# Where an MoE layer's down weights are issued from: SyncE's common queue, or ScalarE's queue behind an eviction

## The chip, the cores and the metric

The kernel runs on one core of a Trainium2 chip. The metric is the device time of the whole program in microseconds. The profile's span runs from the first to the last instruction of one profiled execution; that execution's own time is a little longer than the span.

## The reference, cut to what matters

The model has two layers. Each has a mixing half (three head groups, an output projection) and a hierarchical MoE over 512 tokens of width 1024: 32 experts, each token sent to two of them, the hidden width 512. All is float32.

```python
def expert_block(args):
    rows, e = args
    xb = x_pad[rows]
    return (jax.nn.silu(xb @ w_gate[e]) * (xb @ w_up[e])) @ w_down[e]
```

The rows of an expert are weighted by the router and added to the residual. w_gate and w_up are 1024 x 512 for each expert, w_down is 512 x 1024: 2 MiB each, so 6 MiB for an expert and 192 MiB for a layer, read once.

## The kernel before, in words

**Buffers.** Nine slots of 2 MiB in SBUF hold the weights of three experts: expert e has its gate weights in slot 3(e%3), up weights in the next, down weights in slot 3(e%3)+2. The first twelve experts have a fourth gate slot ("tenth", in two pieces). `slot_tile` names them; in the profile they appear as `ring`, `raw_qd`, `hbuf` and `ninth_slot`.

**TensorE** goes, for each e, through `gate_up(e+1)` (L928, L929, 16 pairs of matmuls), `hidden(e)` (four transposes, L945), `pick_part` (tokens of a later group, L920, up to e=26; two dummy matmuls for e from 27 to 29), and `down(e)` (L958, L960, 8 pairs). `gate_up(e)` waits for the gate and up weights of e and counts semaphore "gu"; `down(e)` waits for the down weights of e and counts "dn". At the end `combined(b)` (L982) multiplies the rows of the last two experts, kept in SBUF, into PSUM, eight matmuls for each of four token blocks.

**ScalarE** goes, for each e, through `gate_exp(e+1)` (L1314, a tanh of the gate), `picked` (L1307), and `rows(e)` (L1321), which evicts the down product into `y_sb` once "dn" has reached e+1 and the store of expert e-2 is out.

**GpSimd** waits for each eviction and scatters the rows of expert e to DRAM (L2100, experts 0 to 29, called LATE). When all are stored, it gathers rows by token in eight indirect DMAs (L2110); VectorE adds them weighted to x (L1877, twice for each block) and then the combined block (L1882). The order on VectorE is: gathered block 0, gathered 1, combined 0, gathered 2, combined 1, and so on.

**SyncE** issues the weight transfers, in one queue and in the order of its program. For experts 0 to 2 they are issued one by one as buffers come free. After that, step e of the loop (L486 to L495) waits until `gate_up(e-3)` is done, issues gate weights (of e+1 up to step 13, none in step 14, of e from step 15), then the up weights of e, then, through `down_weights(e-1)`, waits until `down(e-4)` is done and issues the down weights of e-1. The last, of expert 31, follow by themselves. So from step 15 the queue holds gate e, up e, down e-1, gate e+1, and so on; it ends gate 30, up 30, down 29, gate 31, up 31, down 30, down 31. After it comes the small parameter pack of the next layer, and after the gathers the next layer's input projection weights.

Nothing else issues a large transfer in the MoE stage: ScalarE issues one 64 KB load at the program's start, GpSimd the scatters and gathers.

Of the kernel before, what the change touches and what calls it, by code (L numbers as in the profile page):

```python
# [39 lines left out]
NE = 32  # L40
# [46 lines left out]
def trunk(nc, x_in, w_in, w_out, pack, s5p, gains, wg, wu, wd, consts, out):  # L87
    ctx = ExitStack()
    with ctx:
# [3 lines left out]
        def sem(name):  # L93
            return ctx.enter_context(nc.semaphore(name))
# [155 lines left out]
        def load_w_in(sp, layer, i):  # L250
# [42 lines left out]
            dn="PE: down", ye="ACT: expert rows evacuated", cb="PE: weighted selections turned, rows combined",  # L293
# [17 lines left out]
        slots = [slot_even + [sem(f"slot{i}_{j}") for i in range(3, 6)] + slot_third + tenth for j in range(L)]  # L311
# [3 lines left out]
        def of_layer(layer):  # L315

            return sems[layer], lambda name: PER_LAYER[name] * layer if name not in BY_LAYER else 0
# [45 lines left out]
        slot_tile = [ring[:, i, :] for i in range(6)] + list(THIRD)  # L363
# [57 lines left out]
        def sync_program(sp, layer):  # L421
            s, on = of_layer(layer)
            slot = slots[layer]
# [31 lines left out]
            base = layer * NE  # L455

            def gate_weights(e):
                to = gate_slot(e)
                if to == 9:
                    sp.dma_start(TENTH[0], wg[base + e, :, 0:FF * (KT - 1)]).then_inc(slot[9], 16)  # L460
                    sp.dma_start(TENTH[1], wg[base + e, :, FF * (KT - 1):FF * KT]).then_inc(slot[9], 16)
                else:
                    sp.dma_start(slot_tile[to], wg[base + e]).then_inc(slot[to], 16)
# [15 lines left out]
            gate_weights(3)  # L479
            sp.wait_ge(s["dest"], on("dest") + 2)  # L480
            sp.dma_start(slot_tile[6], wg[base + 2]).then_inc(slot[6], 16)
            def down_weights(e):
                sp.wait_ge(s["dn"], e - 2)
                sp.dma_start(slot_tile[3 * (e % 3) + 2], wd[base + e]).then_inc(slot[3 * (e % 3) + 2], 16)

            for e in range(3, NE):  # L486
                at = 3 * (e % 3)
                sp.wait_ge(s["gu"], e - 2)
                if e + 1 < FOUR_GATES + 3:
                    gate_weights(e + 1)  # L490
                elif e >= FOUR_GATES + 3:
                    gate_weights(e)
                sp.dma_start(slot_tile[at + 1], wu[base + e]).then_inc(slot[at + 1], 16)
                if e >= 4:
                    down_weights(e - 1)  # L495
            down_weights(NE - 1)

            if layer < L - 1:
                sp.dma_start(pk[:, :], pack[layer + 1]).then_inc(s_pack, 16)
# [13 lines left out]
            with sp.If(n_over > 0):  # L513
                with sp.Fori(0, n_over) as i:
                    e_over = sp.value_load(over_i[0:1, bass.ds(i, 1)], min_val=0, max_val=NE - 1)
                    e = layer * NE + e_over
# [546 lines left out]
        def scalar_program(act, layer):  # L1063
            s, on = of_layer(layer)
# [179 lines left out]
            for q in range(8):  # L1244
                act.wait_ge(s["kp"], on("kp") + q + 1)
                to = (Kf if q < 4 else Kb)[:, 4 * (q % 4):4 * (q % 4) + 4, :, :].rearrange("p g i c -> p (g i c)")
# [45 lines left out]
            def picked(n):  # L1292
                group, part = divmod(n, GRP)
                act.wait_ge(s["xp"], n + 1)
                if group >= 2:
                    act.wait_ge(s["gu"], GRP * (group - 1))
                if group == 0:
                    half, at = divmod(part, 2)
                    for i in range(4):
                        k = 4 * at + i  # L1300
                        ins = A(xT[0][:, k, WIN * half:WIN * half + WIN], pb[n % 2][:, WIN * i:WIN * i + WIN], ACT.Copy,
                                scale=gain2[:, k:k + 1])
                    ins.then_inc(s["xp_e"], 1)
                    return
                for i in range(2):
                    k = 2 * part + i
                    ins = A(xT[group % 2][:, k, :], pb[n % 2][:, GC * i:GC * i + GC], ACT.Copy, scale=gain2[:, k:k + 1])  # L1307
                ins.then_inc(s["xp_e"], 1)
# [7 lines left out]
            def rows(e):  # L1316
                par = e % 2
                act.wait_ge(s["dn"], e + 1)
                if e >= 2:
                    act.wait_ge(y_out[par], 16 * (e // 2) + STORED * layer)  # L1320
                A(y_sb[par], pb[5 + par][:, :], ACT.Copy, scale=0.5).then_inc(s["ye"], 1)  # L1321

            picked(0)
            picked(1)
            gate_exp(0)
            for e in range(NE):
                if e + 1 < NE:
                    gate_exp(e + 1)
                if 1 <= e < GRP - 1:
                    picked(GRP + 2 * e - 2)  # L1330
                    picked(GRP + 2 * e - 1)
                elif e and e + 1 + GRP < NE:
                    picked(e + 1 + GRP)
                rows(e)
                if e == 0:
                    picked(2)
                    picked(3)
                if e == KEPT_AT:
                    act.wait_ge(s["gu"], KEPT_AT + 1)
                    for b in range(NB):  # L1340
                        A(kept[:, b, :], x[:, b, :], ACT.Copy, scale=rstd[:, b:b + 1]).then_inc(s["kept"], 1)
                if e == COUNTED:
                    act.wait_ge(s["dest"], on("dest") + 2)
                    n_over = act.value_load(over_i[0:1, NOVER:NOVER + 1], min_val=0, max_val=NOVER)
# [770 lines left out]
        with nc.Block() as block:  # L2115
            @block.sync
            def _(sp):
                sp.dma_start(x[:, 0, :], x_in[0:P]).then_inc(s_x[0], 16)
                for b in range(1, NB):
                    sp.dma_start(x[:, b, :], x_in[P * b:P * b + P]).then_inc(s_x[b], 16)  # L2120
                sp.dma_start(pk[:, :], pack[0]).then_inc(s_pack, 16)
                load_w_in(sp, 0, 0)
                sp.dma_start(C[:, P:CONST_W], consts[:, P:CONST_W]).then_inc(s_consts, 16)
                for i in (1, 4, 2, 3):
                    load_w_in(sp, 0, i)
                sp.wait_ge(s_zeroed, 1)
                for layer in range(L):
                    sync_program(sp, layer)
                for b in range(NB):
                    sp.wait_ge(shared["moe"], 3 * NB * L + b + 1)  # L2130
                    sp.dma_start(out[P * b:P * b + P, :], kept[:, b, :]).then_inc(s_out, 16)
                sp.wait_ge(s_out, 16 * NB)
# [7 lines left out]
            @block.scalar  # L2140
            def _(act):
                act.dma_start(ident, consts[:, 0:P]).then_inc(s_ident, 16)
                act.wait_ge(s_zeroed, 1)
                nc.scalar.activation(small[:, 63:64], minus_half, ACT.Exp)
                for layer in range(L):
                    scalar_program(act, layer)
                for b in range(NB):
                    mean_squares(act, L, b)
# [144 lines left out]
```

## Time and profile before

| | |
|---|---|
| median of 3 runs | 1645.04 us (1643.19 to 1646.95) |
| the profiled execution's own time | 1646.97 us |
| its span | 1644.8 us |
| MoE stage of layer 0 (TensorE's first gate_up to the last addition to x) | about 350 to 824 us |
| MoE stage of layer 1 | about 1165 to 1634 us |
| TensorE busy, of the span | 95% |
| DMA over the span | 468.77 MB, mean 285 GB/s |

All times in the views are in microseconds from the span's start. A busy TensorE is one with matmuls in flight. The digits of the page's slices are tenths of a slice of about 41 us. A DMA's "to landing" runs from its issue to its semaphore. For the `SPq` rows the engine is SyncE's queue.

### The profile page before, as it was taken

What the parts mean: (1) busy time and instruction counts of PE and PEld (TensorE: products, weight loads), DVE (VectorE), ACT (ScalarE), POOL (GpSimd) and SP (SyncE); (2) the same over time, 40 slices, a digit from 0 to 9 for tenths busy, and PEclk for the clock granted to TensorE, in tenths of its full rate; (3) what the DMA queues carried; (4) which work ended last, traced back from release to release, by engine and by line L of the source; (5) the groups of instructions that cost most, each with busy time, mean ns of one, the idle gap of its engine ahead of it and who ended that gap; (6) DMA issues with size and microseconds to landing.
All of it is one profiled execution on the core that took longest, in us unless ns stands there. A gap on an engine that the chain in (4) does not pass through costs nothing.

```text
span 1644.8 us, 20585 instructions
## 1 busy us (share of the span) xinstructions
PE 1562.3 (95%) x8354; PEld 819.5 (50%) x8354; DVE 625.5 (38%) x1226; ACT 431.2 (26%) x778; POOL 378.5 (23%) x440
## 2 busy tenths in 40 slices
PE   8999999989999999998899999999899999999985
PEld 5645666556444444443357556655554444444432
DVE  1786635462122212211427965274521222123115
ACT  3554741211111111111235547302111111111112
POOL 5572870000000000000364538500000000000004
PEclk9999999999999999999999999999999999999998
DMA  9300403669999999999840013056699999999996
GB/s 395 124 1 14 142 1 82 261 274 402 413 428 426 427 428 426 428 425 428 339 185 1 1 34 122 1 154 271 273 411 418 426 426 427 427 427 427 427 428 250
DMA packets 54946, 468.77 MB, mean 285 GB/s; under 512 B 19081, under 2 KB 19209, under 8 KB 28322
## 3 DMA queue, kind: packets, MB, share of 16 engines
q1 hardware_dynamic: 47602, 451.12, 66.3%
q0 software_dynamic: 7104, 16.24, 2.7%
q8 instruction: 69, 1.13, 0.3%
q14 instruction: 27, 0.22, 0.0%
q10 hardware_dynamic: 144, 0.07, 0.0%
HBM read 446.44 MB, written 26.74 MB: 288 GB/s over the span
## 4 chain that ended last, share of the span: by engine, by line
PE 75%; DMA 15%; DVE 6%; ACT 2%; issue 1%; POOL 1%; SPq 0%; POOLq 0%; DVEq 0%
PE bank L928 20%; DMA ring<-wu 13%; PE bank L586 11%; PE bank L958 9%; PE bank L920 7%; PE bank L722 7%; PE bank L661 2%; PE bank L580 2%; PE bank L648 2%; PE bank L676 2%; DVE x L1877 1%; DMA expert_rows<-raw_qd,store_rows 1%; PE bank L945 1%; PE bank L892 1%; PE bank L557 1%
## 5 line engine op out<-in xcount | busy, mean ns | idle before, releaser
L929 PE MATMUL bank<-ring,hbuf 128*64 128x512 f32 x704 | 311.4, 596 | 0.0
L2100 POOL DMA_INDIRECT expert_rows<-raw_qd,store_rows x60 | 58.9, 981 | 1051.5 <-ACT raw_qd L1321 887.6
L928 PE MATMUL bank<-ring,hbuf 128*64 128x512 f32 x640 | 282.9, 595 | 14.9 <-DMA ring<-wu 14.4
L1851 DVE COPY raw_qd<-bank 128x256 f32<-128x256 f32 x64 | 27.2, 425 | 671.5 <-PE bank L945 671.5
L586 PE MATMUL bank<-hbuf,ring 128*128 128x512 f32 x480 | 210.0, 594 | 0.0
L928 PEld LDWEIGHTS bank<-ring,hbuf 128*64 128x64 f32 x640 | 86.9, 137 | 193.2 <-issue 193.2
L928 PE MATMUL bank<-raw_qd,hbuf 128*64 128x512 f32 x372 | 163.7, 593 | 7.7 <-DMA hbuf<-wu 5.4
L958 PE MATMUL bank<-ring,raw_qd 128*64 128x512 f32 x352 | 160.5, 598 | 5.2 <-DVE raw_qd L1851 5.2
L960 PE MATMUL bank<-ring,raw_qd 128*64 128x512 f32 x352 | 160.5, 598 | 0.0
L920 PE MATMUL bank<-raw_qd,x 128*128 128x192 f32 x896 | 159.5, 332 | 0.0
L1314 ACT ACTIVATE raw_qd<-bank 64x512 f32<-64x512 f32 x64 | 37.8, 591 | 434.0 <-PE bank L929 434.0
L920 PEld LDWEIGHTS bank<-raw_qd,x 128*128 128x128 f32 x896 | 144.2, 190 | 3.5
L586 PEld LDWEIGHTS bank<-hbuf,ring 128*128 128x128 f32 x480 | 90.2, 190 | 109.3 <-issue 107.7
L929 PE MATMUL bank<-hbuf 128*64 128x512 f32 x320 | 141.0, 593 | 0.0
L722 PE MATMUL bank<-ring,raw_qd 128*128 128x512 f32 x256 | 114.0, 594 | 1.5 <-issue 1.5
L928 PEld LDWEIGHTS bank<-raw_qd,hbuf 128*64 128x64 f32 x372 | 50.3, 137 | 110.1 <-issue 110.1
L929 PEld LDWEIGHTS bank<-ring,hbuf 128*64 128x64 f32 x704 | 95.7, 137 | 0.0
L1321 ACT ACTIVATE raw_qd<-bank 128x512 f32<-128x512 f32 x64 | 38.2, 597 | 196.5 <-PE bank L960 196.5
L958 PEld LDWEIGHTS bank<-ring,raw_qd 128*64 128x64 f32 x352 | 44.6, 136 | 89.6 <-issue 83.0
L1307 ACT ACTIVATE hbuf<-bank,norm_gain 128x192 f32<-128x192 f32 x112 | 41.0, 417 | 142.2 <-PE bank L920 142.2
L722 PEld LDWEIGHTS bank<-ring,raw_qd 128*128 128x128 f32 x256 | 47.5, 190 | 57.2 <-issue 56.5
L958 PE MATMUL bank<-ninth_slot,raw_qd 128*64 128x512 f32 x160 | 72.9, 599 | 1.0 <-DVE raw_qd L1851 1.0
(383 smaller groups left out, 2264.6 us busy)
## 6 DMA issues: line engine op xcount, KB each, us to landing
ring<-wu SPq DMA_DIRECT2D x44, 2048.0 KB, 24.3
ring<-wd SPq DMA_DIRECT2D x44, 2048.0 KB, 23.7
ring<-wg SPq DMA_DIRECT2D x40, 2048.0 KB, 21.7
ninth_slot<-wd SPq DMA_DIRECT2D x20, 2048.0 KB, 23.8
hbuf<-wu SPq DMA_DIRECT2D x20, 2048.0 KB, 23.4
raw_qd<-wg SPq DMA_DIRECT2D x18, 2048.0 KB, 20.8
ring<-w_in SPq DMA_DIRECT2D x8, 2048.0 KB, 15.3
raw_qd<-wg SPq DMA_DIRECT2D x6, 1792.0 KB, 11.6
```

What stands on the lines that cost most here:

```text
L580: last = mm(bank[:, 256 * half:256 * half + 256], hT[:, k, P * b:P * b + P], w[:, k, 256:512], start=(k == 0), stop=(k == KT - 1))
L586: last = mm(bank[:, :], w[:, k, c:c + P], hT[:, k, :], start=(k == 0), stop=(k == KT - 1))
L722: last = mm(bank[:, :], mixed[k][:, P * b:P * b + P], w_o[half][:, k, :], start=(k == tiles[0]), stop=(k == tiles[-1]))
L920: last = mm(pb[n % 2][:, GC * i:GC * i + GC], x[:, b, P * k:P * k + P], pick[:, b, :], start=(b == 0), stop=(b == NB - 1))
L928: mm(pb[2 + par][0:CAP, :], tokens[:, k, :], gates[k], start=(k == 0), stop=(k == KT - 1))
L929: last = mm(pb[2 + par][CAP:P, :], tokens[:, k, :], ups[:, k, :], start=(k == 0), stop=(k == KT - 1))
L958: mm(pb[5 + par][0:CAP, :], hidT[par][:, k, :], downs[:, k, 0:512], start=(k == 0), stop=(k == FT - 1))
L960: last = mm(pb[5 + par][CAP:P, :], hidT[par][:, k, :], downs[:, k, 512:1024], start=(k == 0), stop=(k == FT - 1))
L1307: ins = A(xT[group % 2][:, k, :], pb[n % 2][:, GC * i:GC * i + GC], ACT.Copy, scale=gain2[:, k:k + 1])
L1314: A(e_e, pb[2 + e % 2][0:CAP, :], ACT.Tanh, scale=0.5).then_inc(s["ee"], 1)
L1321: A(y_sb[par], pb[5 + par][:, :], ACT.Copy, scale=0.5).then_inc(s["ye"], 1)
L2100: G.indirect_dma_start(out=half_rows, out_offset=bass.IndirectOffsetOnAxis(ap=store_i[:, e:e + 1], axis=0), in_=y_sb[e % 2], in_offset=Non ...
```

## The change

The down weights of experts 3 to 31 leave SyncE's program. ScalarE issues them in its own queue: in `rows(e)`, behind the eviction of expert e's rows, it issues the down weights of expert e+3 into the slot that `down(e)` has just read. SyncE's loop now has gate and up weights alone; the wait for "dn" ahead of the parameter pack stays as one wait for NE-3.

```diff
@@ sync_program
-            def down_weights(e):
-                sp.wait_ge(s["dn"], e - 2)
-                sp.dma_start(slot_tile[3 * (e % 3) + 2], wd[base + e]).then_inc(slot[3 * (e % 3) + 2], 16)
-
             for e in range(3, NE):
...
                 sp.dma_start(slot_tile[at + 1], wu[base + e]).then_inc(slot[at + 1], 16)
-                if e >= 4:
-                    down_weights(e - 1)
-            down_weights(NE - 1)
+            sp.wait_ge(s["dn"], NE - 3)
@@ scalar_program, rows(e)
                 A(y_sb[par], pb[5 + par][:, :], ACT.Copy, scale=0.5).then_inc(s["ye"], 1)
+                if e + 3 < NE:
+                    to = 3 * (e % 3) + 2
+                    act.dma_start(slot_tile[to], wd[layer * NE + e + 3]).then_inc(slots[layer][to], 16)
```

## Rows read from the trace of the kernel before

**Rows 1.** Stage windows: us, length, busy of PE, PEld, DVE, ACT, POOL, PEclk, DMA share, GB/s
```profile
380.00:436.80 56.80, 56.80 (x294) 29.61 (x291) 12.56 (x32) 8.55 (x19) 2.92 (x3) 1.00 0.98 398
436.80:640.00 203.20, 203.20 (x1015) 93.27 (x1012) 41.30 (x97) 28.09 (x58) 14.60 (x15) 1.00 1.01 427
640.00:778.20 138.20, 129.28 (x615) 57.10 (x613) 26.97 (x61) 17.16 (x35) 9.75 (x10) 0.99 1.01 427
```
**Rows 2.** Chain of waits, end of layer 0: start, us, what
```profile
740.85 37.35 DMA ring<-wu
...
778.34 0.61 PE bank L928
...
785.42 0.41 PE bank L945 x4
...
790.03 0.61 ACT raw_qd L1321
...
791.41 9.10 DMA expert_rows<-raw_qd,store_rows
...
801.33 0.99 POOL raw_qd L2110
...
813.84 1.22 DVE x L1882
```
**Rows 3.** Chain of waits, end of layer 1
```profile
1602.53 0.61 ACT raw_qd L1321
...
1603.91 8.17 DMA expert_rows<-raw_qd,store_rows
...
1625.68 1.22 DVE x L1882
```
**Rows 4.** Who TensorE waited for, 640 to 800: us, times, longest
```profile
PE bank L928 <- DMA ring<-wu: 7.2, 5, 2.1
PE bank L928 <- DMA hbuf<-wu: 2.2, 3, 1.5
```
**Rows 5.** Line L2100, the scatters: DMA to landing
```profile
DMA to landing us min/median/max: 7.5/8.1/9.6
```
**Rows 6.** Line L484, down weights: DMA to landing
```profile
DMA to landing us min/median/max: 9.6/25.4/38.7
```
**Rows 7.** ScalarE in order of time: start, us, line, operation, idle before
```profile
459.93 0.59 ACT L1314 ACTIVATE raw_qd<-bank 64x512 f32<-64x512 f32 x1 [6.27 <-PE bank L929]
...
473.57 0.59 ACT L1314 ACTIVATE raw_qd<-bank 64x512 f32<-64x512 f32 x1 [6.27 <-PE bank L929]
...
809.60 0.60 ACT L1321 ACTIVATE raw_qd<-bank 128x512 f32<-128x512 f32 x1 [3.96 <-PE bank L960]
...
1622.10 0.60 ACT L1321 ACTIVATE raw_qd<-bank 128x512 f32<-128x512 f32 x1 [3.96 <-PE bank L960]
```
**Rows 8.** TensorE in order of time: gate_up(31) of each layer, then the combination
```profile
793.35 0.61 PE L928 MATMUL bank<-ring,hbuf 128*64 128x512 f32 x1 [1.45 <-DMA ring<-wu]
...
1605.84 0.61 PE L928 MATMUL bank<-ring,hbuf 128*64 128x512 f32 x1 [1.45 <-DMA ring<-wu]
...
810.34 7.14 PE L982 MATMUL bank<-raw_qd 64*128 64x512 f32 x32 [0.79 <-ACT raw_qd L1321]
```
**Rows 9.** SyncE's queue in order of time: the last down weights of each layer
```profile
775.04 0.33 SPq L484 DMA_DIRECT2D ring<-wd  x1
...
1587.53 0.33 SPq L484 DMA_DIRECT2D ring<-wd  x1
```
**Rows 10.** DMA issues between 773 and 777 us: KB each, us to landing
```profile
ring<-wd SPq DMA_DIRECT2D x1, 2048.0 KB, 28.2
```
**Rows 11.** DMA issues between 1585 and 1590 us
```profile
ring<-wd SPq DMA_DIRECT2D x1, 2048.0 KB, 28.5
```
**Rows 12.** Line L2110, the gathers: DMA to landing
```profile
DMA to landing us min/median/max: 4.5/6.2/6.4
```
**Rows 13.** Line L493, issues of up weights: ns of one, min/median/max
```profile
L493 SPq DMA_DIRECT2D ring<-wu x40: 432/438/1612, 359.9 to 1568.3; - x40
```

## The prediction, made before the change was run

> **What bounds the kernel now.** I read the page's slices first, then windows over the MoE stages, TensorE's waits, the chain of waits at each layer's end, and the landing times of the transfers. In layer 0 the DMA engines run at 398 GB/s from 380 to 436.8 us and at 427 with a share of 1.01 from then on, while TensorE is busy without a gap until 640 and then falls to 129.28 of 138.20 us [rows 1]. So there are two limits at once. TensorE takes 13.64 us for an expert (two tanh of ScalarE, one for each expert, start at 459.93 and 473.57 [rows 7]). DMA takes longer: 3 transfers of 2.097 MB at 427 GB/s are 14.73 us on the mean of the engines, and at the end gate_up(30) and gate_up(31) start at 778.34 and 793.35 [rows 2, 8], 15.0 us apart, or 5.00 us for a transfer. TensorE first eats the lead of prefetched weights; from about 670 us it waits in each expert for the up weights, 9.4 us in eight waits [rows 4]. DMA has a backlog at all times from 437 us on: what an expert waits for is then decided by how many bytes are served ahead of its up weights.
>
> The chain at the end [rows 2]: the up weights of expert 30 land at 778.20, gate_up(30), down(29), the eviction of rows 29 at 790.03, their scatter (9.10 us), the gathers at 801.33, the additions to x, the first combined block at 813.84. Layer 1 has the same chain [rows 3]. The transfers behind up 30 in SyncE's order are down 29, gate 31, up 31, down 30, down 31: the last was issued at 775.04 and took 28.2 us, so it lands at 803.2 [rows 9, 10]. That is 25.0 us, five transfers, after up 30. The last two of them are wanted late, and the chain isn't behind them.
>
> **The change, part by part.** *Issues.* 29 issues of down weights for each layer go from SyncE to ScalarE. An issue on SyncE takes 0.43 us, 1.61 at most [rows 13]; I take 0.4 on ScalarE, bounded by 0 and 1.6. Behind an eviction ScalarE has nothing to do until the next tanh, with 6.27 us idle ahead of that [rows 7]. That idle time hides even 1.6 us: cost 0. Without that cover it would be 29 x 0.4 = 12 us a layer. In the last steps nothing is issued (e+3 is beyond 31 from e=29). Queued behind the issue on ScalarE are the tanh and the next token tiles, both with that cover. The issue comes 0.6 us after dn (the eviction) in place of at dn; SyncE's program reached its own wait for dn before TensorE had done the down, so nothing else was ahead of it. The moved transfer thus starts at nearly the same moment. The wait that rows(e) has for the store of expert e-2 is long over: a scatter lands in 9.6 us at most [rows 5], and it was issued 27 us earlier. The scatter now meets two streams in place of one; even doubled, to 19 us, it is inside 27.
>
> SyncE loses its waits for dn. They never held gate or up weights back, because dn(e-4) comes ahead of gu(e-2) on TensorE: gain 0, bounded by 0 and the 0.3 us of an issue.
>
> *The order of service, which is the change.* Down weights now stand in a queue of their own. How the engines divide themselves between two queues is shown by the third one there is: a scatter issued into a backlog lands after 8.1 us, 9.6 at most [rows 5], while down weights at the back of SyncE's queue take 25.4 us in the median and 38.7 at most [rows 6]. Within each expert's 15.0 us the down weights take 5.0 us of service, and gate and up the other 10.0: the total is the same, but the down weights come early. They are wanted one expert after they land or later.
>
> *What stands ahead of up 30 afterwards.* Before, at 778.20: gate and up to 30, down to 28. After: gate and up to 30, down to 30, and the start of down 31. Its issue: dn(28) came at 775.04 [rows 9], 11.7 us after gate_up(29) began (778.34 less 15.0), plus 0.6 of eviction, so 2.7 us ahead of up 30. At half rate that is 0.27 of a transfer, less its start: 0.2. Left behind up 30 are gate 31, up 31 and 0.8 of down 31, 2.8 x 5.00 = 14.0 us of the 25.0. The last byte is still due at 803.2, since the same bytes come at the same rate. So up 30 lands 11.0 us later. The bounds: 10.0 with nothing of down 31 ahead, 12.7 with all 2.7 us of service given to it.
>
> The Trainium skill (DMA: Bandwidth & Descriptors, section Queues, rings and completion order) has an engine drain a whole packet, typically 9 to 17 descriptors, from one queue before it turns to the next. A down transfer would then pass in one turn and not at half rate, and up 30 would be at the 12.7 us end; path A below would give 9.8 + 10.7 = 20.5 us for the two layers, 1665.5. The scatters' landing shows that there are turns and not how long one is, so this stands as an estimate inside my range.
>
> *The two paths to the first combined block.* Path A, rows 29: 11.0 us later. Its scatter then starts at 802.4, when the weights are nearly in, in place of among them. Its 9.10 and 8.17 us [rows 2, 3] shrink; the nearest row without that stream is the gathers' 6.2 us [rows 12], which I take. The bounds are no gain and this one; a scatter faster still changes nothing, by path B. Layer 0: 11.0 - 2.9 = 8.1. Layer 1: 11.0 - 2.0 = 9.0. Path B, down(31): up 31 is now the last byte, at 803.2. Until now gate_up(31) began at 793.35 and the last eviction at 809.60 [rows 7, 8], 16.25 us later, so it comes at 819.45; 0.74 to the combination (810.34), 1.8 for its first quarter of 7.14 [rows 8]: the block can be added at 822.0, against 813.84, 8.2 later. In layer 1 the last byte lands at 1587.53 + 28.5 = 1616.0 [rows 9, 11]; 1622.10 - 1605.84 = 16.26; 1616.0 + 16.26 + 2.54 = 1634.8 against 1625.68 [rows 3]: 9.2 later. B decides in both, narrowly: 8.2 + 9.2 = 17.4 us. If the scatters gain nothing, A decides: 11.0 twice, 22.0; with 12.7 it is 25.4.
>
> What follows (the next layer's weights, its norm) hangs on the gathers and on x and moves along. Early in the stage the loss doesn't show: the lead covers it, and it only ends sooner. TensorE loses about 1.3 us of lead for each expert (15.0 against 13.64), so 11 us of it end the lead about eight experts earlier: waits begin near 560 us in place of 670.
>
> *The rate with two large streams* isn't in the trace. I take 427 GB/s, what it is with one and the scatters [rows 1]. The far row below is 398, from the early part; at that rate 430 us of stage would grow by 31 us in each layer. Above: the engines' mean is 14.73 us for an expert and the landings go by 15.0, the slowest engine; were the second queue to even that out, 0.27 x 28 = 7.6 us a layer come back.
>
> **The sum.** 1646.97 (the profiled execution) + 17.4 = 1664.4. It lies 1.93 above the runs' median, 1645.04; for the median the forecast is 1662.4.
>
> **The rivals.** *SyncE's queue is served first* (the other sign). Then gate and up weights overtake down weights, and up 30 lands ahead of down 28, a transfer or 5.0 us earlier; but down(29) needs down 29, which is there at 783.2 (778.20 + 5.0), where it now starts at 786.3 (785.42, plus the hidden rows). Gain 3.1 a layer: 1645.0 - 6.2 = 1638.8. The point where the sign turns is the landing time of a down transfer: above the 25.4 us of now it goes this way, below it goes mine. Against it: the scatters' 8.1 us, for all they are small. 0.08.
>
> *The order doesn't matter.* Transfers of both queues are served by age, and up 30 stays where it is: 1645. For it: down weights are issued at the same moments as now, and total service is the same. Against it: the scatters, again. 0.11. The Trainium skill (same page, section Issuing engines are not separate DMA queues) says that issuing from several engines saves only the sequencer's time; as a statement on bandwidth the trace's constant 427 GB/s agrees, and if it were all, this rival would hold.
>
> *Two streams cost rate.* Packets of two tensors alternate in each engine and the rate falls by 2.5% or more: 430 x 0.025 = 11 us a layer beside the 17.4, 1684 or longer. For it: 398 GB/s in the early part; against: there the buffers were full, a better reason. 0.09.
>
> **How the numbers follow.** The forecast has 0.72; its own range is 1654 to 1671 (some rate won, to 25.4 us lost). The stated range goes from 1644 to 1671, so it takes in the second rival and leaves out 0.17, the first and the third. A measurement of this kernel tells 0.2%, 3.3 us, from no change: slower 0.81, same 0.11, faster 0.08.
>
> **What would show it.** Landing of ScalarE's down weights near 10 us where it was 25.4; of up weights at the end unchanged, near 37. TensorE's waits for up weights to begin near 560 us and sum up to some 20 us a layer in place of 9.4. DMA at 427 GB/s from 437 us to the end. The eviction of rows 29 at about 801 us in place of 790.03, gate_up(31) at about 803 in place of 793.35, the last scatter near 6 us, the first combined block at about 822. Down weights landing after 20 us or more, or gate_up(30) still at 778, would prove the reading wrong. So would a rate under 420, though the time might then be near mine.

## The result, and the profile after

The changed kernel takes 1667.8 us in the median (1663.72 to 1668.82, four runs), the kernel before 1644.43 beside it: ratio 1.0133, 95% interval 1.0116 to 1.015, some 22 us slower (the two medians are 23.4 us apart). 1662.4 was forecast, with a range of 1644 to 1671. The profiled execution has a span of 1665.8 us against 1644.8, 21.0 us more; what is read from traces below adds up to this difference, not to that of the medians.

The lines of the changed kernel are numbered differently: L922 and L923 are gate_up, L939 the transposes, L952 and L954 down, L976 the combination, L1308 the tanh, L1315 the eviction, L1318 the issue of down weights, L2097 the scatters, L2107 the gathers, L1848 VectorE's copy of the transposed hidden rows, L1879 the addition of the combined block.

The stage windows of the changed kernel answer to [rows 1]; the columns are the same:

```profile
380.00:436.80 56.80, 56.80 (x292) 29.53 (x290) 11.56 (x29) 8.55 (x19) 2.92 (x3) 1.00 1.00 415
436.80:640.00 203.20, 198.43 (x976) 91.19 (x974) 39.53 (x94) 27.49 (x57) 14.54 (x15) 0.99 1.01 427
```

The DMA rate is what it was, 427 GB/s from 436.8 us on: two large streams cost nothing of it. TensorE now has gaps before 640 us, where it had none.

The chain of waits at the end of layer 0, for [rows 2]:

```profile
747.87 37.39 DMA ring<-wu
...
785.39 0.61 PE bank L922
...
809.10 4.91 another core or an unknown queue
814.03 0.43 DVE raw_qd L1848
...
818.21 0.61 ACT raw_qd L1315
818.95 2.00 PE bank L976 x8
821.05 1.22 DVE x L1879
```

gate_up(30) starts at 785.39 in place of 778.34. The first combined block is added at 821.05 in place of 813.84, and the chain no longer goes over the scatter and the gathers but over the last expert, down(31), its eviction (818.21) and the combination. Between them stands a step that has no counterpart before, 4.91 us with an unknown releaser.

The last expert on TensorE and ScalarE, in order of time, for [rows 7, 8]. In the 5.88 us ahead of the eviction of rows 30 ScalarE waits over that same stretch:

```profile
800.38 0.61 PE L922 MATMUL bank<-ring,hbuf 128*64 128x512 f32 x1 [1.43 <-DMA ring<-wu]
```
```profile
807.50 0.59 ACT L1308 ACTIVATE raw_qd<-bank 64x512 f32<-64x512 f32 x1 [5.67 <-PE bank L923]
813.97 0.60 ACT L1315 ACTIVATE raw_qd<-bank 128x512 f32<-128x512 f32 x1 [5.88 <-remote]
818.21 0.60 ACT L1315 ACTIVATE raw_qd<-bank 128x512 f32<-128x512 f32 x1 [3.64 <-PE bank L954]
```

The times from issue to landing, of the down weights (line L1318, now ScalarE's queue; [rows 6] before), then of the scatters (line L2097; [rows 5]):

```profile
DMA to landing us min/median/max: 9.9/14.6/15.9
```
```profile
DMA to landing us min/median/max: 3.3/11.0/12.4
```

Down weights land 14.6 us after their issue in place of 25.4, and never after more than 15.9. Their share of the engines is read from windows on the DMA queues (q1 is SyncE's queue, q10 ScalarE's: packets, MB, share). The down weights of expert 29 are issued at 754.29. The first fence is 754.29 to 757 us, in which q10 moves nothing and has no line; the second 757 to 758; the third 762 to 764:

```profile
q1 hardware_dynamic: 79, 1.16, 100.8%
```
```profile
q1 hardware_dynamic: 25, 0.36, 84.8%
q10 hardware_dynamic: 3, 0.05, 11.5%
```
```profile
q10 hardware_dynamic: 28, 0.46, 53.7%
q1 hardware_dynamic: 30, 0.43, 50.4%
```

The two queues take turns at equal shares, but the second moves nothing of the new transfer in its first 3 us.

A clean ruler for all that follows is the time from the first tanh of a stage (expert 0) to its last (expert 31): it leaves out where a stage begins. First and last tanh of each layer, first of the kernel before, then of the changed one (its last of layer 0 is the 807.50 above):

```profile
359.51 0.59 ACT L1314 ACTIVATE raw_qd<-bank 64x512 f32<-64x512 f32 x1 [6.30 <-PE bank L929]
800.47 0.59 ACT L1314 ACTIVATE raw_qd<-bank 64x512 f32<-64x512 f32 x1 [5.70 <-PE bank L929]
1172.44 0.59 ACT L1314 ACTIVATE raw_qd<-bank 64x512 f32<-64x512 f32 x1 [6.30 <-PE bank L929]
1612.97 0.59 ACT L1314 ACTIVATE raw_qd<-bank 64x512 f32<-64x512 f32 x1 [5.69 <-PE bank L929]
```
```profile
358.48 0.59 ACT L1308 ACTIVATE raw_qd<-bank 64x512 f32<-64x512 f32 x1 [6.30 <-PE bank L923]
1182.66 0.59 ACT L1308 ACTIVATE raw_qd<-bank 64x512 f32<-64x512 f32 x1 [6.30 <-PE bank L923]
1631.02 0.59 ACT L1308 ACTIVATE raw_qd<-bank 64x512 f32<-64x512 f32 x1 [5.64 <-issue]
```

The stage so measured is 441.0 us in layer 0 of the kernel before and 440.5 in layer 1, and 449.0 and 448.4 in the changed kernel. The whole span then adds up: the first tanh 1.0 us earlier, +8.1 for the stage of layer 0, +3.2 from its last tanh to the first of layer 1, +7.8 for the stage of layer 1, +2.9 from there to the end: 21.0.

### The profile page after: what moved, and what is told of

Its sections match the earlier page's. It is cut to its first block, busy times and chain, and to the rows that moved or that the text cites. A ratio compares the mean times of both kernels' runs of the same rounds, so it can differ in the third digit from the quotient of the medians.

```text
span 1665.8 us, 20586 instructions
## 1 busy us (share of the span) xinstructions
PE 1572.2 (94%) x8354; PEld 827.9 (50%) x8354; DVE 626.7 (38%) x1226; ACT 431.1 (26%) x778; POOL 378.3 (23%) x440
## 4 chain that ended last, share of the span: by engine, by line
PE 67%; DMA 23%; DVE 6%; ACT 2%; issue 2%; another core or an unknown queue 1%; POOL 0%; SPq 0%; POOLq 0%; DVEq 0%
DMA ring<-wu 18%; PE bank L922 17%; PE bank L580 11%; PE bank L952 7%; PE bank L716 7%; PE bank L914 5%; DMA hbuf<-wu 4%; PE bank L574 2%; PE bank L642 2%; PE bank L655 1%; PE bank L670 1%; PE bank L551 1%; PE bank L898 1%; PE bank L886 1%; PE bank L770 1%
## 5 line engine op out<-in xcount | busy, mean ns | idle before, releaser
L923 PE MATMUL bank<-ring,hbuf 128*64 128x512 f32 x704 | 310.1, 594 | 0.0
L922 PE MATMUL bank<-ring,hbuf 128*64 128x512 f32 x640 | 281.3, 593 | 23.5 <-DMA ring<-wu 22.9
L2097 POOL DMA_INDIRECT expert_rows<-raw_qd,store_rows x60 | 58.8, 979 | 1068.4 <-ACT raw_qd L1315 902.3
L1848 DVE COPY raw_qd<-bank 128x256 f32<-128x256 f32 x64 | 27.2, 425 | 690.8 <-PE bank L939 668.8
L922 PEld LDWEIGHTS bank<-ring,hbuf 128*64 128x64 f32 x640 | 85.9, 137 | 199.5 <-issue 199.5
L922 PE MATMUL bank<-raw_qd,hbuf 128*64 128x512 f32 x372 | 165.5, 598 | 12.8 <-DMA hbuf<-wu 10.4
L952 PE MATMUL bank<-ring,raw_qd 128*64 128x512 f32 x352 | 162.2, 604 | 8.7 <-DVE raw_qd L1848 7.6
L954 PE MATMUL bank<-ring,raw_qd 128*64 128x512 f32 x352 | 162.2, 604 | 0.0
L1308 ACT ACTIVATE raw_qd<-bank 64x512 f32<-64x512 f32 x64 | 37.8, 591 | 449.9 <-PE bank L923 444.2
L923 PE MATMUL bank<-hbuf 128*64 128x512 f32 x320 | 142.8, 600 | 0.0
L922 PEld LDWEIGHTS bank<-raw_qd,hbuf 128*64 128x64 f32 x372 | 50.4, 138 | 115.9 <-issue 115.9
L923 PEld LDWEIGHTS bank<-ring,hbuf 128*64 128x64 f32 x704 | 94.6, 137 | 0.0
L952 PEld LDWEIGHTS bank<-ring,raw_qd 128*64 128x64 f32 x352 | 44.9, 137 | 94.4 <-issue 85.6
L1315 ACT ACTIVATE raw_qd<-bank 128x512 f32<-128x512 f32 x64 | 38.2, 597 | 201.7 <-PE bank L954 189.6
L952 PE MATMUL bank<-ninth_slot,raw_qd 128*64 128x512 f32 x160 | 72.9, 598 | 1.0 <-DVE raw_qd L1848 1.0
## 6 DMA issues: line engine op xcount, KB each, us to landing
ring<-w_in SPq DMA_DIRECT2D x8, 2048.0 KB, 13.5
```

Of the source, the lines that this page charges most:

```text
L922: mm(pb[2 + par][0:CAP, :], tokens[:, k, :], gates[k], start=(k == 0), stop=(k == KT - 1))
L923: last = mm(pb[2 + par][CAP:P, :], tokens[:, k, :], ups[:, k, :], start=(k == 0), stop=(k == KT - 1))
L952: mm(pb[5 + par][0:CAP, :], hidT[par][:, k, :], downs[:, k, 0:512], start=(k == 0), stop=(k == FT - 1))
L954: last = mm(pb[5 + par][CAP:P, :], hidT[par][:, k, :], downs[:, k, 512:1024], start=(k == 0), stop=(k == FT - 1))
L1308: A(e_e, pb[2 + e % 2][0:CAP, :], ACT.Tanh, scale=0.5).then_inc(s["ee"], 1)
L2097: G.indirect_dma_start(out=half_rows, out_offset=bass.IndirectOffsetOnAxis(ap=store_i[:, e:e + 1], axis=0), in_=y_sb[e % 2], in_offset=Non ...
```

## The experiments

**Theory O** is order of service: the loss is made of the down transfers that are served ahead of the last up weights. Its rival, **theory Q**, is that the second queue costs by itself.

**1. The last three in their old places.** On the changed kernel:

```diff
@@ SyncE's loop, behind the up weights of step e
+                if e > 28 + 1:
+                    down_weights(e - 1)
-            sp.wait_ge(s["dn"], NE - 3)
+            down_weights(NE - 1)
@@ rows(e)
-                if e + 3 < NE:
+                if e + 3 <= 28:
```

> Edit on the changed kernel: ScalarE issues the down weights of experts 3 to 28 only; those of 29, 30 and 31 go back to SyncE's queue at the places they had before (after up 30, after up 31, and last). Theory O (order of service: the loss is made of the down transfers served ahead of the last up weights): up 30 again has only down weights up to 28 ahead of it, so gate_up(30) starts at 776 to 779 us in layer 0 where the changed kernel had 785.4, and the whole loss is gone although 26 of 29 down transfers a layer still use the second queue: 1639 to 1646 us, ratio 0.997 to 1.001. Theory Q (the second queue itself costs: rate, alternation, ScalarE's issues): 26/29 of the 23 us remain, 1664 to 1667 us, ratio 1.012 to 1.014, and gate_up(30) stays near 785.

Measured: 1655.97 us, ratio 1.0066 (1.0053 to 1.008). Half of the loss is gone, neither all nor a tenth of it. The last four tanh of layer 0 say why:

```profile
762.76 0.59 ACT L1314 ACTIVATE raw_qd<-bank 64x512 f32<-64x512 f32 x1 [7.60 <-PE bank L929]
776.26 0.59 ACT L1314 ACTIVATE raw_qd<-bank 64x512 f32<-64x512 f32 x1 [8.34 <-PE bank L929]
789.76 0.59 ACT L1314 ACTIVATE raw_qd<-bank 64x512 f32<-64x512 f32 x1 [8.34 <-PE bank L929]
803.25 0.59 ACT L1314 ACTIVATE raw_qd<-bank 64x512 f32<-64x512 f32 x1 [4.18 <-PE bank L929]
```

They come every 13.5 us, where DMA had set 15.0. With the down weights out of the way the up weights are there in time, and now TensorE is the bound: three experts give back 3 x 1.5 = 4.5 us and no more. The stages measure 444.9 and 445.0, 4.1 and 3.3 below the changed kernel's. The profiled execution is 14.2 us below the changed kernel's, and the other 6.6 of that come back behind the stages. There the last eviction is late by 1.0 and 1.2 us and not by 1.6 and 3.6, and the granted clock is 0.996 in the mean of the span against 0.990; how the 6.6 divide wasn't tested. Both theories missed the time; theory O had left out that lost time is caught up only at the pace at which TensorE beats DMA.

**2. One queue, down weights ahead.** On the kernel before, no second queue. `down_weights(e)` waits for `down(e-3)`; from step 16 on it is called here and no longer behind the up weights:

```diff
                 sp.wait_ge(s["gu"], e - 2)
+                if e >= 16:
+                    down_weights(e)
                 ... gate, up ...
-                if e >= 4:
+                if 4 <= e < 16:
                     down_weights(e - 1)
...
```

> Edit on the kernel before: SyncE's queue alone, ScalarE issues nothing; from expert 16 on a step waits for the down of expert e-3 and issues down e, then gate e, up e. So the order of the bytes is near that of the changed kernel (down weights up to 30 ahead of up 30), with a single queue. Theory O: gate_up(30) 10 us later than before, 786 to 789 us in layer 0, and nearly the same loss as the change: 1661 to 1670 us, ratio 1.010 to 1.016. Theory Q: no second queue, so no loss: 1643 to 1648, ratio 0.998 to 1.002.

Measured: 1731.57 us, ratio 1.0521 (1.0504 to 1.0538), far outside both. The window 580 to 820 us of this kernel, columns as above:

```profile
580.00:820.00 240.00, 206.95 (x942) 89.85 (x940) 39.56 (x89) 25.39 (x52) 13.61 (x14) 0.93 0.91 377
```

377 GB/s at a share of 0.91: the queue runs dry. Gate and up weights wait in SyncE's program for `down(e-3)`, which ends more than an expert's 13.6 us after `gate_up(e-3)` has freed their own slots. So this run changed the moment of issue as well as the order, and it doesn't tell the theories apart. It shows what an order bought with a later issue costs: more than the order.

**3. Each down transfer one expert later.** On the changed kernel:

```diff
-                if e + 3 < NE:
+                if 1 <= e and e + 2 < NE:
...
```

The two lines below it, not shown here, take the slot and the weights of e + 2 in place of e + 3.

> Edit on the changed kernel: in rows(e) ScalarE issues the down weights of expert e+2 in place of e+3 (from e=1), so each comes one expert later, still in its own queue. Ahead of up 30 are then down weights up to 29 in place of 30: one transfer of 5.0 us less. Theory O: gate_up(30) 5 us earlier than in the changed kernel (780 to 781.5 in layer 0), 1654 to 1659 us, ratio 1.006 to 1.009. Theory Q: the number of transfers in the second queue is the same, so 1666 to 1669, ratio 1.013 to 1.015.

Measured: 1665.42 us, ratio 1.0126 (1.0109 to 1.0144). The stages are 449.2 and 449.5, as in the changed kernel or 1 us more: no 5 us. By its time of 1665.42 alone this run stands nearer to theory Q's 1666 to 1669 us than to theory O's 1654 to 1659. The window of the early part shows where the 5 us are:

```profile
380.00:436.80 56.80, 56.80 (x294) 29.56 (x292) 10.98 (x26) 8.54 (x19) 2.93 (x3) 1.00 0.93 370
```

370 GB/s in place of 415: 45 x 56.8 / 427 = 6.0 us of idle DMA at the stage's start, when one slot less is being filled. One transfer fewer stands ahead of the last up weights, and one transfer fewer had been moved by the time the queue filled up. Both ends of the account belong to theory O, and my expectation had looked at one of them. Read so, the run fits theory O; it does not exclude theory Q, which the next runs do. What's ahead of the last transfer counts from the moment at which DMA never idles again.

**4 and 5. The seam further forward.** The seam is the expert up to which ScalarE issues the down weights; behind it SyncE does, in the old order. As experiment 1 (seam at 28), with the seam at 12, or at 20:

```diff
@@ SyncE's loop
-                if e > 28 + 1:
+                if e > 12 + 1:
@@ rows(e)
-                if e + 3 <= 28:
+                if e + 3 <= 12:
```

> Edit on the changed kernel: ScalarE issues the down weights of experts 3 to 12 (10 of 29 a layer), SyncE those of 13 to 31 in the order of the kernel before. Theory O (what counts is the bytes served ahead of the last experts' up weights, and TensorE can catch up by 15.0 - 13.6 = 1.4 us an expert once they are held back): 19 experts give 26 us of catching up, so nothing of the 8 us lag is left at expert 31; the stage up to the last tanh is 438.5 to 441 us in layer 0 (before 441.0), the time 1640 to 1646 us, ratio 0.996 to 1.000, a little below the kernel before if the fuller queue of the first 57 us (415 against 398 GB/s, 2.3 us) is kept. Theory Q (the second queue costs by itself): 10/29 of 23 us, 1652 to 1654 us, ratio 1.005.

> The same with the seam at 20: ScalarE issues the down weights of experts 3 to 20, SyncE those of 21 to 31. Theory O: the changed kernel's lag behind the kernel before is at most 8 us, the 10 or so experts left give 14 us of catching up, so again nothing is left: 1640 to 1647 us, ratio 0.996 to 1.001. Theory Q: 18/29 of 23 us, 1658 to 1661 us, ratio 1.008 to 1.009.

Measured: 1645.01 us, ratio 1.0 (0.999 to 1.001), and 1644.22 us, ratio 0.999 (0.9977 to 1.0002). Theory Q wanted 1.005 and 1.008. With 18 of 29 transfers a layer in the second queue nothing is left of the loss, since those of the last experts are back in order with enough experts behind the seam. The stages are 439.4 and 440.4 (12), and 439.3 and 439.7 (20): 0.2 to 1.6 us shorter than before. The intervals don't separate either kernel from the kernel before, so neither is called a gain. After the seam at 20 the tanh come every 13.6 us (14.4 at times) for seven experts, then every 15.0 again. The waits of TensorE from 640 to 800 us of that kernel, against [rows 4]:

```profile
PE bank L928 <- DMA ring<-wu: 4.0, 3, 1.5
PE bank L958 <- DVE raw_qd L1854: 2.1, 4, 0.5
PE bank L928 <- DMA hbuf<-wu: 1.4, 1, 1.4
```

**6. Only the last three in the second queue.**

```diff
-                if e + 3 < NE:
+                if 29 <= e + 3 < NE:
...
```

SyncE keeps those of experts 3 to 28, at their old places.

> The reverse: ScalarE issues only the down weights of experts 29, 30 and 31, SyncE those of 3 to 28 as in the kernel before. Theory O: down 29 and down 30 are served ahead of up 30 and not behind it, 10 us, which nothing can catch up any more: gate_up(31) 8 to 10 us later than before and nearly the whole loss, 1660 to 1668 us, ratio 1.009 to 1.014, with 3 of 29 transfers a layer in the second queue. Theory Q: 3/29 of the loss, 1646 to 1648 us, ratio 1.001.

Measured: 1668.27 us, ratio 1.0136 (1.0117 to 1.0155): the full loss of the change, with 3 of its 29 transfers in each layer, and 0.3 us above theory O's range. TensorE's waits from 745 to 800 us:

```profile
PE bank L928 <- DMA hbuf<-wu: 10.9, 1, 10.9
...
PE bank L928 <- DMA ring<-wu: 1.1, 1, 1.1
```

What the changed kernel spreads over a dozen experts stands here as one wait of 10.9 us, ahead of gate_up(29). gate_up(28) starts at 747.39 and gate_up(29) at 771.90, 24.5 us or nearly five transfers apart in place of three: besides down 27, gate 29 and up 29 the engines serve down 29, issued at 746.30, and most of down 30, issued at 759.10. The stages are 450.4 and 449.4 us, 9.4 and 8.9 more than before for two transfers.

**7. One place ahead, one queue.** On the kernel before:

```diff
                 sp.wait_ge(s["gu"], e - 2)
+                if e >= 16:
+                    down_weights(e - 1)
                 ... gate, up ...
-                if e >= 4:
+                if 4 <= e < 16:
                     down_weights(e - 1)
```

> Edit on the kernel before, one queue: from step 16 on SyncE issues the down weights of expert e-1 ahead of gate e and up e in place of behind them. That is one transfer more ahead of each up transfer; the issue of gate and up comes 6 us later (at the end of a down in place of a gate_up), under a backlog of 24 us or more. Theory O: the last tanh 5 us later in each stage (446 us after the first in layer 0 in place of 441.0) and 1653 to 1658 us, ratio 1.005 to 1.008, without any second queue. Theory Q: no change, 1643 to 1648 us.

Measured: 1656.49 us, ratio 1.0059 (1.0044 to 1.0074). The first and last tanh of layer 0:

```profile
359.24 0.59 ACT L1316 ACTIVATE raw_qd<-bank 64x512 f32<-64x512 f32 x1 [6.30 <-PE bank L931]
...
803.98 0.59 ACT L1316 ACTIVATE raw_qd<-bank 64x512 f32<-64x512 f32 x1 [5.70 <-PE bank L931]
```

444.7 us, and 445.6 in layer 1: 3.8 and 5.1 us more than before for one transfer of 5.0 us, without any second queue, and with DMA at 427 GB/s from 436.8 to 778.2 us. This is the test that experiment 2 should have been. Experiments 4 to 7 settle it: theory Q is out (18 transfers in the second queue for nothing, 3 for everything), and theory O holds with two additions, the catching up (1) and the idle DMA at the start (3).

**8 to 10. The late end of down(30).** In the changed kernel the eviction of rows 30 comes 6.47 us after the last tanh in layer 0 and 6.82 in layer 1, and 4.57 in both before; TensorE's matmuls are recorded at their usual times. What is new there is that the gathers begin 4.9 and 4.5 us ahead of that tanh, where they began 0.86 behind it and 0.08 ahead. The first gather of the changed kernel in layer 0, and the eviction of rows 30 before, 4.57 us behind the tanh at 800.47:

```profile
802.61 0.99 POOL L2107 DMA_INDIRECT raw_qd<-expert_rows,dest_i  x1 [3.17 <-DMA expert_rows<-raw_qd,store_rows]
```
```profile
805.04 0.60 ACT L1321 ACTIVATE raw_qd<-bank 128x512 f32<-128x512 f32 x1 [3.98 <-PE bank L960]
```

Theory G says that the gathers cause the delay, theory N that something else on TensorE's side does. One run has the gathers wait for down(30), one for gate_up(31), and one repeats the changed kernel:

```diff
             pool.wait_ge(s["gu"], LATE)
+            pool.wait_ge(s["dn"], NE - 1)      # gathers_after_down
---
-            pool.wait_ge(s["gu"], LATE)
+            pool.wait_ge(s["gu"], NE)          # gathers_after_gate_up
```

> Edit on the changed kernel: GpSimd starts the gathers only once down(30) has finished. In the changed kernel the semaphore of down(30) comes 1.9 us later than its last matmul's modelled end, in both layers, while the gathers run. Theory G (the gathers running beside down(30) hold it up): rows(30) then starts 12.07 - 7.50 = 4.6 us after the tanh of expert 31, as in the kernel before, in place of 6.5 us. Theory N (something else on TensorE's side): it stays at 6.5 us. The time itself is 0 to 12 us above the changed kernel's, since the gathers start some 9 us later.

> Edit on the changed kernel: GpSimd starts the gathers once gate_up(31) is finished in place of gate_up(29), so some 5.5 us later than in the changed kernel and at the point where they start in the kernel before (0.9 us after the last tanh). Theory G (gathers under way ahead of down(30) are what delays it): rows(30) and rows(31) come 4.6 and 9.1 to 10 us after the last tanh in place of 6.5 and 10.7 (layer 0), 6.8 and 12.8 (layer 1); the first combined block is added at 13.4 us after it in place of 13.6 and 15.6, so the time is 0 to 3 us below the changed kernel's in this call. Theory N (the delay belongs to TensorE's side): rows(30) stays at 6.5 to 6.8 us and the time rises by up to 3 us.

> The changed kernel again, unaltered, on the same chip as the run beside it: both theories 1664 to 1669 us, with rows(30) 6.4 to 6.9 us after the last tanh if the delay belongs to the kernel, and 4.6 us if it was an accident of the one profiled execution.

Measured: 1672.44 us (a single execution, so no interval), 1664.01 us (ratio 1.0111, 1.0094 to 1.0128) and 1668.06 us (1.0134, 1.0111 to 1.0156). The last tanh and the two evictions behind it in layer 0, first with the gathers behind gate_up(31), then of the changed kernel again:

```profile
807.50 0.59 ACT L1308 ACTIVATE raw_qd<-bank 64x512 f32<-64x512 f32 x1 [5.65 <-PE bank L923]
812.07 0.60 ACT L1315 ACTIVATE raw_qd<-bank 128x512 f32<-128x512 f32 x1 [3.98 <-PE bank L954]
816.74 0.60 ACT L1315 ACTIVATE raw_qd<-bank 128x512 f32<-128x512 f32 x1 [4.07 <-PE bank L954]
```
```profile
807.90 0.59 ACT L1308 ACTIVATE raw_qd<-bank 64x512 f32<-64x512 f32 x1 [5.66 <-PE bank L923]
814.38 0.60 ACT L1315 ACTIVATE raw_qd<-bank 128x512 f32<-128x512 f32 x1 [5.89 <-remote]
820.32 0.60 ACT L1315 ACTIVATE raw_qd<-bank 128x512 f32<-128x512 f32 x1 [5.34 <-PE bank L954]
```

4.57 us against 6.48, and 9.24 against 12.42. With either wait both evictions are on time in both layers; without one they are late in all four stages of the two profiles. So gathers that start several microseconds ahead of down(30) delay its end, and theory G holds for rows 30. Starting them 5.5 us later makes the kernel some 4 us faster in the medians. The intervals of the two ratios (to 1.0128, and from 1.0111) overlap, so it is the evictions that show it, and the 4 us go with them.

The other profiles bear this out for rows 30: with gathers 4.9 and 4.5 us ahead of the last tanh the three-transfer kernel (experiment 6) has them at 6.40 and 5.30, and wherever gathers start 1.2 us ahead or later they come at 4.56 to 4.58. For the last eviction the start of the gathers doesn't settle it: in experiment 3 they start 0.1 us ahead and 0.1 behind, and rows 31 still come at 11.21 and 9.96 in place of 9.13; in experiment 1 they start about 1 us ahead, and rows 31 come at 10.13 and 10.37. What delays those is open.

## Why the prediction was right, and where it wasn't

*Issues on ScalarE for nothing*: as forecast. An issue takes 0.334 us there, and experiment 5 does 18 of them a layer at no cost.

*Turns at equal shares, the rate kept, the order as the price*: right. Equal shares stand in the window on the queues, 427 GB/s in the stage windows, and the price in experiments 4 to 7. So the rivals fall: SyncE's queue isn't served first and age doesn't decide (14.6 us to land against 25.4), and the rate doesn't suffer.

The Trainium skill (DMA: Bandwidth & Descriptors, section Queues, rings and completion order) lets an engine drain a whole packet, typically 9 to 17 descriptors, before it turns. By the landing times the trace disagrees as far as that would mean a down transfer at full rate in one turn: it takes at least 9.9 us, and the shares over 2 us are 53.7 and 50.4%. The other rule weighed, that issuing from several engines saves only issue time (the Trainium skill, same page, section Issuing engines are not separate DMA queues), holds for bandwidth and not for this kernel's time, which moved by 1.33%.

*A down transfer lands in about 10 us*: 14.6. The start lag was left out. The second queue moves nothing in the first 3 us behind its issue, half rate takes 9.8, and the last packets come late: of the transfer issued at 754.29, 0.02 MB moved in the two microseconds before it landed at 770.

*0.2 of down 31 ahead of up 30, so up 30 comes 11.0 us later*: mis-sized, it was 7.05 us (785.39 against 778.34), or 8.1 by the ruler. Down 31 was issued at 782.09, 3.3 us ahead of gate_up(30), and in those 3.3 us nothing of it was served: that makes 10.0, my lower bound. The other two come from the step *the last byte is still due at 803.2*: it was there at 800.24 (gate_up(31) at 800.38), and since this stage began 1.0 us earlier, 1.9 us sooner on its own clock; 2.5 in layer 1. Of this, at most 0.6 us is the last scatter (128 rows of 2 KB, 0.25 MB), which used to be among the weights and now comes behind them. What the rest is stays open. The fuller early window (415 against 398 GB/s, 2.3 us) would be enough in layer 0, but windows that lie alike in layer 1 (57 us from 1203 and from 1193 us) have 407 against 408 and show nothing of the kind. The last byte is that of the slowest engine: in the 3 us before it the DMA share is 0.43, and 0.35 before the change.

*Path B decides, 8.2 and 9.2 us*: the right path, by the chain. In layer 0 it gave 7.2 us (8.2 with the earlier start), in layer 1 10.7 by the ruler. The hit in layer 0 is luck, as two errors cancel: up 31 came 7.0 us later and not 9.9, and the 16.25 us from there to the last eviction, taken over from before, became 17.83. In the repeated changed kernel (experiment 10) the two layers gave 10.3 and 11.1. In layer 1 the 16.26 us became 19.88. Two windows of the changed kernel there, 1637 to 1638.5 and 1638.5 to 1640 us, columns as in the stage windows:

```profile
1637.00:1638.50 1.50, 0.12 (x2) 0.12 (x4) 0.57 (x2) 0.60 (x1) 0.00 (x0) 1.00 1.01 388
1638.50:1640.00 1.50, 1.50 (x4) 0.32 (x6) 1.46 (x2) 0.00 (x0) 0.00 (x0) 0.51 1.03 421
```

TensorE stands idle for the late end of down(30), and down(31) then runs at the lower level, 1.2 GHz, so the delay is paid twice there; in layer 0 the clock stayed at 1.00. That term failed: it assumed that the same instructions take the same time with other traffic beside them. Experiments 8 to 10 show the gathers as the cause of the first part.

*The last scatter near 6 us, bounded by the gathers' 6.2*: it took 3.3 in layer 0 and 3.7 in layer 1. As path B decides, that changed nothing, but it lets the gathers begin early.

*Waits begin near 560 us and sum to some 20*: the first is at about 589, with 16.1 us in layer 0, 4.8 of them ahead of 640 (the 9.4 before count up to gate_up(31), and so do these). The lag was 8 us and not 11.

*What follows moves along*: it lost 3.0 us more between the first combined block of layer 0 and the stage of layer 1. The clock row of the changed kernel from 830 to 835 us, columns as in the stage windows, with the granted clock third from the end:

```profile
830.00:835.00 5.00, 5.00 (x22) 4.80 (x23) 0.98 (x1) 2.16 (x4) 2.84 (x6) 0.50 0.59 208
```

That is the level of 1.2 GHz, after a window (825 to 830) in which TensorE was busy 2.56 of 5 us. Before, the same place had 0.78 and 0.87 in two windows. A second low stretch (0.66 from 1160 to 1170 us) has no counterpart in the profile before. The repeated changed kernel shows that they don't come with the change each time: it loses 0.2 us between the same two points, its clock is 1.00 from 1160 to 1170 us, and its low stretch near 830 us is 0.76 in one window of 5 us and 0.90 in the next. The 3.6 us by which the span's 21.0 exceeds my 17.4 are these 3.0, 1.5 of layer 1's stage and end (10.7 against 9.2) and 0.1 at the end, less the 1.0 of the earlier start. So of these 3.6 us, 3.0 were lost in a place where the repetition lost 0.2, and the rest is mostly the failed term.

## What to carry to other kernels

A queue that never runs dry is an order of service. Whoever moves some of its transfers to a second queue gives them half the engines (here from about 3 us after the issue) until they are through, so they overtake everything that waits, wanted sooner or not; keep in the common queue what is wanted late, above all at the end of a stage, where nothing can be caught up. Price such a move in whole transfers from the last moment at which DMA idled to the last transfer that something waits for, and let lost time be regained only by the difference of the two paces (here 1.4 us an expert). And an edit that changes the order by holding an issue back must first be shown to leave the queue full: here it cost 5%.

## What the runs showed of the hardware that was not expected

- A 2 MiB transfer issued into a second queue at 754.29 us, while the first was backlogged, moved nothing until 757 us and 0.05 MB until 758; then both queues had about half of the engines each (53.7 and 50.4% from 762 to 764).
- With eight indirect gathers started 4.5 to 4.9 us ahead of the last tanh, TensorE's end of down(30), as its waiters see it, comes 1.9 to 2.3 us late, though its matmuls are recorded at their usual starts. The transposes behind them are recorded on time too (811.95), yet VectorE's copy that waits for them starts 2.08 us behind them, at 814.03, where 0.49 us was enough before (804.93 and 805.42), and the first matmul of down(31) then waits 2.10 us for that copy. Gathers that start 1.2 us ahead of the tanh or later leave down(30) alone in every profile; down(31) is late in some of them and not in others. What in the chip carries this was not found: the kernel before also has gathers running beside down(31), and there nothing is late.
- The scatter of one expert's rows takes 3.3 us beside the last packets of the weights (0.16 MB in SyncE's queue from 799 to 801 us), and 11.0 in the median beside two streams, where it took 8.1 beside one.
